# Attention weights transposed on VectorE in 32x32 blocks, with value products of four heads on 32x64 tiles

## The chip, the core and the metric

One core of a Trainium2 chip runs the whole program. TensorE (PE in the profile; PEld is its weight loads) multiplies matrices, VectorE (DVE), ScalarE (ACT) and GpSimd (POOL) work element by element, and SyncE (SP) issues most of the DMAs. SBUF is the on-chip memory of 128 partitions; PSUM takes the results of TensorE in eight banks of 128 x 512 float32. HBM is called DRAM here. The metric is the device time of one execution in microseconds, as a median of several runs. Beside it stands one profiled execution, from which all rows come.

## What is computed

One decoder layer over 512 tokens of width 1024: a token mixer of three parallel branches (RWKV-7, a sparse attention with three sub-branches called NSA, and sliding-window attention with sinks called SWA), gates, an output projection and a SwiGLU feed-forward part. The change touches the two attentions. Each has 8 query heads in 2 key groups (g), 4 heads (j) to a group, with 64 columns a head. What matters is:

```python
s = einsum('bgrqd,bgkd->bgrqk', q * HEAD_DIM ** -0.5, k) + rel_bias     # scores and a bias by distance
p = masked_softmax(s, mask)                                             # SWA has a sink in the denominator
o = einsum('bgrqk,bgkd->bgrqd', p, v)                                   # the value product
out = gate[0] * o_compressed + gate[1] * o_selected + gate[2] * o_window # NSA alone
```

For the 512 tokens all causal keys belong to the selected and to the window sub-branch, so both are causal attentions over 128 (i + 1) keys for the block i of 128 queries. The compressed sub-branch (`cmp`) has at most 31 keys. SWA has 128 keys for block 0 and 256 for the others.

## The kernel before

All products are in float32 precision. The dense projections split each operand into a high and a low part and do three products of 128x128 weights with 512 columns; such a set of three over 128 rows of the contraction is called a chunk, and eight chunks are a tile (a job). TensorE runs its instructions strictly in the order in which the program issues them. The attention is latency-bound by itself, so the program weaves it with dense tiles: at each step of the attention `fill(PT_ATT + n)` runs `FILL[PT_ATT + n]` chunks, two at each of 39 points (line 279).

The dense products are all recorded on L2318 (in `steps`, line 2288). When a tile begins (its first chunk), TensorE waits until the high parts of the whole tile are split (`w_hi`, line 2295). In the attention GpSimd makes these parts, a quarter of a tile (two chunks) at a time: a CAST for the high part (L777) and a subtraction for the low part (L808). In its loop (line 842) it first weighs step n - 1 and then splits up to `FILLED[PT_ATT + n] + 8` chunks, so it is ahead by about one tile.

The attention has 36 steps (`STEPS`, line 262). For each query block i there is a `cmp` step, then NSA steps for the selected (b = 0) and window (b = 1) sub-branches; after all four blocks come the SWA steps. A step covers both key groups, with two heads of each at up to 256 keys, and one head of each at 384 and 512 keys. What happens to step n, engine by engine:

- TensorE in iteration n: `qk(n)` (L2625 with split operands, L2630 for block 0, L2636 for `cmp`), the dense chunks, then `p_transpose(n - 2)` (recorded on L2332, a helper), then `pv(n - 3)` (L2683, and L2673 for `cmp`).
- VectorE: `scores(n)` adds the bias and takes the running extreme (L1809), `weights(n - 1)` takes the reciprocal (L1825), `first_half(n - 2)` copies one half of the transposed weights out of PSUM (L1832), then it evicts finished dense tiles.
- ScalarE: `exps(n)` (L1073), `second_half(n - 2)`, the other half of the copy (L1082), and `group_out`, which evicts the finished output of a block of 128 queries (L1086).
- GpSimd: `weigh(n - 1)` multiplies the weights by the reciprocal and the gate (L837, L839 for SWA, L828 for `cmp`), then the splits. Before the SWA steps it also writes the sink's column (L846).

The weights lie in EB as 128 queries by keys. TensorE transposes them in blocks of 128x128 into two PSUM banks, and VectorE and ScalarE copy them into PTB (keys by queries). A value product then takes 128 keys by 64 value columns (VT) as its stationary operand and one head's 128 queries as its moving columns; the two key groups go to the two column halves of the array. A float32 product leaves two records in the trace. EB has three buffers; two banks (R[4] and R[5]) take the outputs of query blocks in turn.

Of the kernel before, what the change touches and what calls it, by code (L numbers as in the profile page):

```python
# [24 lines left out]
F32 = mybir.dt.float32  # L25
# [236 lines left out]
STEPS = []  # L262

# [4 lines left out]

for _i in range(4):
    STEPS.append(("cmp", _i, (), 0))  # L270
    _nj = heads_per_step(P * (_i + 1))
    STEPS += [("nsa", _i, tuple(range(_j, _j + _nj)), _b) for _j in range(0, 4, _nj) for _b in range(2)]
NSA_STEPS = len(STEPS)
for _i in range(4):
    _nj = heads_per_step(min(_i + 1, 2) * P)
    STEPS += [("swa", _i, tuple(range(_j, _j + _nj)), 2) for _j in range(0, 4, _nj)]
# [15 lines left out]
ATT_JOB = NS0 + int(np.sum(_ends - 8 < FILLED[PT_ATT - 1] + 8))  # L292
assert all(j[3] == 8 for j in JOBS[NS0:MERGE0])
# [18 lines left out]
def build(nc, x, w_in, w_branch, w_out, w_gate, w_up, w_down, w2, a2, g2, ck1, ck2, cv1, cv2, sinks, rel_bias,  # L312
# [65 lines left out]
    YHI = at("YHI", 90, [P, 4, T], F32R)  # L378
# [3 lines left out]
    VHI = at("VHI", 90, [P, 4, T], F32R)  # L382
# [8 lines left out]
    VT = at("VT", 24, [P, 3, 4, P])  # L391
    SWQ = at("SWQ", 30, [P, 6, T])
    TBS = at("TBS", 42, [P, NH, 256])
    EB = at("EB", 50, [P, 3, 2, T + 8])
    PTB = at("PTB", 62.25, [P, 2, 2, T])
    TB = at("TB", 74, [P, NH, T])

    QHI, QLO = at("QHI", 90, [P, 4, T], F32R), at("QLO", 98, [P, 4, T], F32R)
    KHI = [at("KHI0", 124.5, [P, T], F32R), None, at("KHI1", 128.5, [P, T], F32R)]
    KLO = [at("KLO0", 130.5, [P, T], F32R), None, at("KLO1", 70.25, [P, T], F32R)]  # L400
    WQHI, WQLO = at("WQHI", 110.5, [P, 4, T], F32R), at("WQLO", 30, [P, 4, T], F32R)
    WKHI, WKLO = at("WKHI", 106, [P, T], F32R), Region(SSUM_AT).take("WKLO", [P, T], F32R)
    GATES = at("GATES", 90, [P, 15, T])
# [8 lines left out]
    small = Region(Z + int(118.5 * KB))  # L412
    HGT = small.take("HGT", [P, 4, 2 * NCMP])
    KCT = small.take("KCT", [P, NCMP])
    GLT = small.take("GLT", [P, 4, 3 * NH])
    CW2 = small.take("CW2", [P, 2, 2, C])
# [4 lines left out]
    VCZ = at("VCZ", 108.5, [P, 4, 2, C])  # L421
# [6 lines left out]
    MT = at("MT", 122, [P, 2, T])  # L428
    DSH2 = at("DSH2", 126, [P, 2, T])
# [59 lines left out]

    spilled = nc.dram_tensor("spilled", (len(SPILLED), P, T), F32, kind="Internal").ap()  # L490
# [8 lines left out]
    DB4 = [DB[0], DB[1], R[0], R[1]]  # L499

# [47 lines left out]
    def split_of(n):  # L548
# [36 lines left out]
    qk_mm, sc_ok, p_exp, rd_ok, p_ok, snk_ok, p_T, pt_dve, pt_act, pv_mm, o_ev = (sem(s) for s in (  # L585
        "qk_mm", "sc_ok", "p_exp", "rd_ok", "p_ok", "snk_ok", "p_T", "pt_dve", "pt_act", "pv_mm", "o_ev"))
# [86 lines left out]
    with block:  # L673
        @block.sync
        def _(sp):
# [5 lines left out]
            for n in range(FF0):  # L681
# [83 lines left out]
        def _(pool):  # L765
# [50 lines left out]
            pool.memset(VCZ[:, :, :, :], 0.0).then_inc(zero_ok, 1)  # L816
# [4 lines left out]
            def weigh(n):  # L821
# [8 lines left out]
                for g in range(2):  # L830
                    for jj in range(len(j)):
                        u = len(j) * g + jj
                        at0 = head_cols(n, jj, kind == "swa").start
                        e, rd = EB[:, n % 3, g, at0:at0 + keys_of(n)], STAT[:, n % 4, 2, u:u + 1]
# [7 lines left out]
            for n in range(NST + 3):  # L842
                if n < NST and STEPS[n][0] == "swa":
                    pool.wait_ge(p_T, n - 2)
                    js, w = STEPS[n][2], keys_of(n) + 1
                    pool.tensor_copy(EB[:, n % 3, :, 0:w * len(js)].rearrange("p g (j c) -> p g j c", c=w)[:, :, :, w - 1:w],  # L846
# [26 lines left out]
        def _(act):  # L873
# [164 lines left out]
            for b in range(2):  # L1038
                act.activation(VT[:, b, :, :], R[2 + b][:, :].rearrange("p (a b) -> p a b", a=4),
                               ACT.Copy).then_inc(vtok_ok, 1)  # L1040

# [3 lines left out]
            for i in range(1, 4):  # L1045
                tokens = slice(i * P, (i + 1) * P)
                act.activation(QHI[:, :, tokens], NQ[:, 0:4, tokens], ACT.Copy).then_inc(split_hi, 1)
# [10 lines left out]
            def exps(n):  # L1058
# [10 lines left out]
                for g in range(2):  # L1069
                    act.wait_ge(sc_ok, 2 * n + g + 1)  # L1070
                    for jj in range(len(j)):
                        u, cols = len(j) * g + jj, head_cols(n, jj, kind == "swa")
                        last = act.activation(EB[:, n % 3, g, cols], EB[:, n % 3, g, cols], ACT.Exp, scale=-1.0,  # L1073
# [3 lines left out]
            def second_half(n):  # L1077
                act.wait_ge(p_T, n + 1)
                if n >= 2:
                    act.wait_ge(pv_mm, n - 1)  # L1080
                w = keys_of(n) * max(1, len(STEPS[n][2]))
                act.activation(PTB[:, n % 2, 1, 0:w], R[3][:, 0:w], ACT.Copy).then_inc(pt_act, 1)  # L1082
# [6 lines left out]
            for n in range(NST + 4):  # L1089
                if n < NST:  # L1090
                    exps(n)
                if 2 <= n < NST + 2:
                    second_half(n - 2)
                if n - 4 in GROUP_END:
                    group_out(GROUP_END.index(n - 4))
# [283 lines left out]
        def _(dve):  # L1379
# [358 lines left out]
            for b in (0, 2):  # L1738
                dve.wait_ge(split_hi, 9 + b // 2)
                dve.tensor_tensor(KLO[b][:, :], NQ[:, 6 + b, :], KHI[b][:, :].bitcast(F32), ALU.subtract).then_inc(split_lo, 1)  # L1740
# [1215 lines left out]
```

## Time and profile before

| | us |
|---|---|
| median of 3 runs | 1001.78 (1001.76 to 1002.13) |
| span of the profiled execution | 999.8 |
| TensorE busy in it | 983.0 (98%) |
| VectorE, ScalarE, GpSimd busy | 692.9, 425.5, 452.3 |
| attention stage of it | 376.7 to 527.0 |

The span is from the first to the last instruction of one execution, the time is what the device reports for a whole one. Of the page, the share of each engine comes first, then the chain of work that ended last, then the groups of instructions. Records of one line are told apart by their tiles (`ps<-EB` and so on) and shapes; `64*64` is the part of the array that a product uses, rows by columns. Matmuls overlap, so the mean duration of one (some 0.27 us) is not what it costs in a row of many: that is read from the spacing of starts, or from the length of a piece of the chain.

### The profile page before, as it was taken

The page shows a single profiled execution, that of the slowest core. Times are in us where ns is not written, and L with a number is a line of the kernel's source. Part 1 is how long each engine was busy: PE and PEld are TensorE (multiplying, and loading weights), DVE is VectorE, ACT ScalarE, POOL GpSimd, SP SyncE. Part 2 cuts the span into 40 slices and gives each one's busy share as a digit, 9 for nine tenths or more (in the row PEclk, how much of TensorE's full clock was granted, in tenths as well). Part 3 has the DMA queues.
Part 4 walks back from the last instruction along what each step waited for, and adds up shares of the span by engine and source line. Part 5 has one row for each costly group of instructions (what it writes and reads, how often), then busy time and mean ns, then how long its engine had stood idle before and what let it go on. Part 6 is the DMA issues. An engine that isn't in the chain of part 4 may idle for free.

```text
span 999.8 us, 19627 instructions
## 1 busy us (share of the span) xinstructions
PE 983.0 (98%) x7920; PEld 799.7 (80%) x7920; DVE 692.9 (69%) x1160; ACT 425.5 (43%) x829; POOL 452.3 (45%) x511
## 2 busy tenths in 40 slices
PE   6999999999999999999999999999999999999997
PEld 5787777777777777777778888888889998888886
DVE  3799796565566956546556882269887865489987
ACT  4134432322314334546555444545444443345563
POOL 3366557254334766656683448446222234510000
PEclk9999999999999999999999999999999999999999
DMA  9345533122223564112113636433322333244452
GB/s 262 89 129 151 122 92 68 24 65 65 67 66 98 157 159 137 49 50 56 52 54 122 193 116 229 131 127 106 106 85 86 112 106 109 86 136 170 157 176 99
DMA packets 149459, 111.48 MB, mean 112 GB/s; under 512 B 21190, under 2 KB 132048, under 8 KB 149369
## 3 DMA queue, kind: packets, MB, share of 16 engines
q1 hardware_dynamic: 145644, 104.16, 35.7%
q10 hardware_dynamic: 3692, 6.07, 2.2%
q8 instruction: 63, 1.03, 0.4%
q14 instruction: 28, 0.22, 0.1%
q0 software_dynamic: 32, 0.00, 0.0%
HBM read 99.70 MB, written 10.52 MB: 110 GB/s over the span
## 4 chain that ended last, share of the span: by engine, by line
PE 86%; DVE 10%; issue 1%; DMA 1%; POOL 1%; ACT 1%; SPq 0%; DVEq 0%; ACTq 0%
PE ps L2318 33%; PE ps L2798 5%; PE ps L2797 5%; PE ps L2802 5%; PE ps L2332 4%; PE ps L2438 3%; PE ps L2683 3%; PE ps L2858 2%; PE ps L2860 2%; PE ps L2859 2%; PE ps L2625 2%; PE ps L2835 2%; PE ps L2832 2%; PE ps L2831 2%; DVE XF L1430 2%
## 5 line engine op out<-in xcount | busy, mean ns | idle before, releaser
L2318 PE MATMUL ps<-HLO,WHI 128*128 128x512 f32 x440 | 178.2, 405 | 0.4 <-issue 0.4
L2318 PE MATMUL ps<-HHI,WHI 128*128 128x512 f32 x440 | 175.5, 399 | 1.0 <-DVE HLO L1462 0.7
L773 POOL TENSOR_TENSOR WLO<-WRAW,WHI 128x1024 fp32r<-128x1024 f32 (+1 forms) x52 | 104.2, 2006 | 106.5 <-ACT WHI L888 106.5
L869 POOL TENSOR_TENSOR WLO<-WRAW,WHI 128x512 fp32r<-128x512 f32 x50 | 72.3, 1453 | 118.8 <-ACT WHI L1230 117.5
L2318 PE MATMUL ps<-HHI,WLO 128*128 128x512 f32 x440 | 118.1, 398 | 0.0
L777 POOL CAST WHI<-WRAW 128x256 fp32r<-128x256 f32 (+1 forms) x133 | 62.7, 472 | 106.5 <-PE ps L2318 106.3
L808 POOL TENSOR_TENSOR WLO<-WRAW,WHI 128x256 fp32r<-128x256 f32 x132 | 105.6, 800 | 10.7
L2318 PEld LDWEIGHTS ps<-HHI,WHI 128*128 128x128 f32 x440 | 82.6, 188 | 23.2 <-issue 4.7
L2318 PEld LDWEIGHTS ps<-HLO,WHI 128*128 128x128 f32 x440 | 82.6, 188 | 22.7 <-issue 5.1
L2318 PEld LDWEIGHTS ps<-HHI,WLO 128*128 128x128 f32 x440 | 80.5, 188 | 18.3 <-issue 1.4
L2798 PE MATMUL ps<-HLO,WHI 128*128 128x512 f32 x200 | 77.9, 389 | 0.0
L2797 PE MATMUL ps<-HHI,WHI 128*128 128x512 f32 x200 | 77.9, 389 | 0.0
L888 ACT ACTIVATE WHI<-WRAW 128x1024 fp32r<-128x1024 f32 (+1 forms) x51 | 43.5, 854 | 71.7 <-PE ps L2318 67.3
L1073 ACT ACTIVATE EB<-EB,STAT 128x257 f32<-128x257 f32 (+5 forms) x96 | 50.4, 526 | 49.5 <-DVE STAT L1809 42.3
L1230 ACT ACTIVATE WHI<-WRAW 128x512 fp32r<-128x512 f32 x69 | 43.0, 629 | 65.7 <-PE ps L2802 42.1
L2802 PE MATMUL ps<-HHI,WLO 128*128 128x512 f32 x200 | 53.5, 389 | 0.0
L837 POOL TENSOR_SCALAR EB<-EB,STAT,GLT 128x128 f32<-128x128 f32 (+3 forms) x64 | 38.6, 615 | 29.2 <-DVE STAT L1825 29.1
L2802 PEld LDWEIGHTS ps<-HHI,WLO 128*128 128x128 f32 x200 | 37.5, 188 | 7.8
L2797 PEld LDWEIGHTS ps<-HHI,WHI 128*128 128x128 f32 x200 | 37.6, 188 | 7.7
L2798 PEld LDWEIGHTS ps<-HLO,WHI 128*128 128x128 f32 x200 | 37.6, 188 | 7.7
L1832 DVE COPY PTB<-ps 128x512 f32<-128x512 f32 (+3 forms) x36 | 20.6, 572 | 32.2 <-PE ps L2332 32.2
L1809 DVE CUSTOM_DVE_ANT_0 EB<-ps,TB 128x128 f32<-128x128 f32 (+3 forms) x64 | 28.2, 488 | 19.2 <-PE ps L2625 16.9
(517 smaller groups left out, 2404.1 us busy)
## 6 DMA issues: line engine op xcount, KB each, us to landing
WRAW<-in_w_in SPq DMA_DIRECT2D x47, 512.0 KB, 4.4
WRAW<-in_w_gate SPq DMA_DIRECT2D x22, 512.0 KB, 3.8
WRAW<-in_w_up SPq DMA_DIRECT2D x22, 512.0 KB, 3.9
WRAW<-in_w_down SPq DMA_DIRECT2D x19, 512.0 KB, 3.4
spilled<-SQ SPq DMA_DIRECT2D x24, 256.0 KB, 2.4
GATES<-spilled SPq DMA_DIRECT2D x6, 768.0 KB, 4.8
WRAW<-in_w_in SPq DMA_DIRECT2D x16, 256.0 KB, 3.7
WRAW<-in_w_branch SPq DMA_DIRECT2D x32, 128.0 KB, 2.9
```

What stands on the lines that cost most here:

```text
L773: return pool.tensor_tensor(lo[:, 0:chunks, :], WRAW[:, n % NRAW, 0:chunks, :], hi[:, 0:chunks, :].bitcast(F32), ALU.subtract)
L777: return pool.tensor_copy(WHI[:, slot_of(n), k0:k1, :], WRAW[:, n % NRAW, k0:k1, :])
L808: lo = pool.tensor_tensor(WLO[:, slot_of(n), k:k + 2, :], WRAW[:, n % NRAW, k:k + 2, :], WHI[:, slot_of(n), k:k + 2, :].bitcast(F32), ALU. ...
L869: pool.tensor_tensor(lo, raw_half(item[1], item[2]), hi.bitcast(F32), ALU.subtract).then_inc(w_lo, 1)
L888: act.activation(split_of(n)[0][:, 0:width_of(n), :], WRAW[:, n % NRAW, 0:width_of(n), :], ACT.Copy).then_inc(w_hi, 1)
L1073: last = act.activation(EB[:, n % 3, g, cols], EB[:, n % 3, g, cols], ACT.Exp, scale=-1.0, bias=st[:, 0, u:u + 1], accum_out=st[:, 1, u:u ...
L1230: act.activation(item_slot(m)[0], raw, ACT.Copy).then_inc(w_hi, 1)
L2318: last = pe.matmul(DB[g % 2][:, :], (wlo if which == "low" else whi)[:, c, :], lo if which == "x_low" else hi, start=a == 0, stop=a == 3 * ...
L2332: return pe.transpose(dst, src, ident[0:n, 0:n])
L2797: pe.matmul(dst, hi[:, kk, :], HHI[:, k, :], start=k == 0, stop=False)
L2798: pe.matmul(dst, hi[:, kk, :], HLO[:, k, :], start=False, stop=False)
L2802: last = pe.matmul(dst, lo[:, kk, :], HHI[:, k, :], start=False, stop=k == 7)
```

## The change

- **Transposes.** `p_transpose` and the copies `first_half` and `second_half` go, and PTB with them. VectorE turns the weights where they lie, one instruction a step (`turned(n - 2)`): each 32x32 block is transposed in place, in EB (for `cmp` from ECB to ECBT).
- **Value products.** After that, partitions 32a to 32a + 31 hold 32 keys of each block of 32, for the 32 queries of quadrant a. So a value product has 32 rows: `V4` holds 32 keys by 64 columns, and the moving operand is 32 queries each of four heads, 128 columns. The four quadrants a write to four banks R[2] to R[5], the two groups to their two halves. All steps that make up four heads are one event, and `pv(e)` runs once for an event, three iterations after its last step.
- **Values.** The values have to lie in every quadrant: ScalarE copies them to VST, a DMA writes them to DRAM (`v_rows`), and four DMAs of 512 KB read them into V4 once for each quadrant, before the first NSA step's exps. The values of SWA go the same way later (`sv_rows`, eight DMAs from the queue of SP, which waits at `SINK_JOB`).
- **Outputs.** Four banks now take one query block, so `pv` of the next block waits for the eviction of the last (`o_ev`), which is four ScalarE instructions (128x128 each).
- **Dense chunks.** `FILL` in the attention is no longer 2 everywhere: 3 and 1 for events of two steps, 3, 2, 3 and 0 for events of four. The sum is still 78.
- **Buffers.** EB has seven slots with a table of who may write when (`HELD`). Many tiles move; the low part of the window keys is made a little later; loads of gates into the place of late tiles wait for the last eviction (`o_ev` 8).

```diff
+    EVENTS.append(tuple(range(n, len(STEPS))))
-PT_ATT = len(FILL); FILL += [2] * (NST + 3)
+PT_ATT = len(FILL)
+for _n in range(NST + 3):
+    _at = EVENTS[EVENT_OF[_n - 3]] if _n >= 3 else (0,)
+    FILL.append({1: (2,), 2: (3, 1), 4: (3, 2, 3, 0)}[len(_at)][_at.index(_n - 3) if _n >= 3 else 0])
...
+                if n == SINK_JOB:
+                    sp.wait_ge(v_out, 32)
+                    sp.wait_ge(sc_ok, 2 * HALF_DONE + 2)
+                    for h in range(2):
+                        for a in range(4):
+                            sp.dma_start(SV4[rows32(a), h, 0, :, :], sv_rows.rearrange("(h c r) n -> h r c n", h=2, r=32)[h])\
+                                .then_inc(v4_in, 16)
...
-                        sp.wait_ge(qk_mm, NST)
+                        sp.wait_ge(*((qk_mm, NST) if d < 4 else (o_ev, 8)))
...
+            act.wait_ge(v_out, 16)
+            for a in range(4):
+                act.dma_start(V4[rows32(a), :, :, :, :].rearrange("p b k c n -> p (b k c) n"),
+                              v_rows.rearrange("b (k r) n -> r (b k) n", r=32)).then_inc(v4_in, 16)
...
             def group_out(o):
-                act.wait_ge(pv_mm, GROUP_END[o] + 1)
-                act.activation(O[:, 1 + o // 4, :, P * (o % 4):P * (o % 4) + P],
-                               R[4 + o % 2][:, :].rearrange("p (a b) -> p a b", a=4), ACT.Copy).then_inc(o_ev, 1)
+                act.wait_ge(pv_mm, EVENT_OF[GROUP_END[o]] + 1)
+                for a in range(4):
+                    t0 = P * (o % 4) + 32 * a
+                    last = act.activation(O[:, 1 + o // 4, :, t0:t0 + 32],
+                                          R[2 + a][:, 0:P].rearrange("p (j t) -> p j t", j=4), ACT.Copy)
+                last.then_inc(o_ev, 1)
...
-            def first_half(n):
...
+            def turned(n):
+                dve.wait_ge(p_ok, n + 1)
...
+                w = keys_of(n) + (STEPS[n][0] == "swa")
+                p = EB[:, SLOT[n], :, 0:w * len(STEPS[n][2])].rearrange("p g (j c) -> p g j c", c=w)[:, :, :, 0:keys_of(n)]
+                dve.transpose(p, p).then_inc(pt_ok, 1)
...
-            def p_transpose(n):
...
-            def pv(n):
+            def pv(e):
+                n = EVENTS[e][0]
...
+                pe.wait_ge(pt_ok, EVENTS[e][-1] + 1)
+                if opens and o:
+                    pe.wait_ge(o_ev, o)
...
+                for k in range(kb):
+                    t = i + 1 - kb + k
+                    for r in range(4):
+                        at0 = P * k + 32 * r
+                        for a in range(4):
                             for g in range(2):
+                                values = V4[rows32(a), b, t, r, half[g]] if kind == "nsa" else SV4[rows32(a), t // 2, 0, 4 * (t % 2) + r, half[g]]
+                                p = EB[rows32(a), slots[0]:slots[-1] + 1:apart, g, 0:w * len(j)]
+                                p = p.rearrange("p s (j c) -> p s j c", c=w)[:, :, :, at0:at0 + 32]
+                                last = pe.matmul(R[2 + a][half[g], 0:P], values, p, start=opens and k == 0 and r == 0,
+                                                 stop=k == kb - 1 and r == 3, skip_group_check=True)
...
-                if 2 <= n < NST + 2:
-                    p_transpose(n - 2)
-                if n >= 3:
-                    pv(n - 3)
+                if n - 3 in EVENT_AT:
+                    pv(EVENT_AT[n - 3])
```

## Rows read from the trace of the kernel before

**Rows 1.** The page: span, and busy us (share) xinstructions of the engines.

```profile
span 999.8 us, 19627 instructions
...
PE 983.0 (98%) x7920; PEld 799.7 (80%) x7920; DVE 692.9 (69%) x1160; ACT 425.5 (43%) x829; POOL 452.3 (45%) x511
```

**Rows 2.** Attention stage: length, busy us (x) per engine, PEclk, DMA share, GB/s.

```profile
376.00:527.00 151.00, 150.73 (x1290) 116.72 (x1290) 82.92 (x313) 76.36 (x243) 102.33 (x189) 1.00 0.23 64
```

**Rows 3.** Chain (start us, us, what), one step of 512 keys.

```profile
466.23 0.91 PE ps L2625 x6
467.13 1.59 PE ps L2318 x6
468.72 0.87 PE ps L2332 x8
469.60 1.02 PE ps L2683 x16
```

**Rows 4.** Chain, value products of a step of 384 keys.

```profile
440.98 0.81 PE ps L2683 x12
```

**Rows 5.** TensorE groups, 370 to 560 us: shapes xcount | busy, mean ns | idle.

```profile
L2683 PE MATMUL ps<-PTB,VT 128*64 128x128 f32 x432 | 30.6, 280 | 0.0
...
L2332 PE MATMUL ps<-CONP,EB 128*128 128x128 f32 x216 | 28.8, 272 | 0.0
```

**Rows 6.** Timeline of TensorE (start, us) in a burst on four 64x64 tiles (RWKV).

```profile
206.07 0.22 PE L2449 MATMUL ps<-MASK,AM 64*64 64x64 f32 x1
206.08 0.22 PE L2450 MATMUL ps<-AM,MASK 64*64 64x64 f32 x1
206.09 0.22 PE L2449 MATMUL ps<-MASK,AM 64*64 64x64 f32 x1
206.09 0.22 PE L2450 MATMUL ps<-AM,MASK 64*64 64x64 f32 x1
206.13 0.22 PE L2449 MATMUL ps<-MASK,AM 64*64 64x64 f32 x1
```

**Rows 7.** VectorE groups in the attention stage.

```profile
L1832 DVE COPY PTB<-ps 128x512 f32<-128x512 f32 x18 | 12.4, 691 | 20.4 <-PE ps L2332 20.4
...
L1745 DVE TENSOR_TENSOR QLO<-NQ,QHI 128x512 fp32r<-128x512 f32 x1 | 1.2, 1219 | 0.0
```

**Rows 8.** Chain around a SWA step at which TensorE waits.

```profile
495.98 0.93 PE ps L2625 x12
...
497.42 0.40 DVE EB L1809
...
498.83 2.16 POOL EB L839 x4
501.00 0.35 POOL WHI L777
...
501.39 0.96 PE ps L2318 x3
```

**Rows 9.** GpSimd groups in the attention stage.

```profile
L808 POOL TENSOR_TENSOR WLO<-WRAW,WHI 128x256 fp32r<-128x256 f32 x41 | 31.5, 767 | 3.4
...
L837 POOL TENSOR_SCALAR EB<-EB,STAT,GLT 128x512 f32<-128x512 f32 x16 | 12.6, 796 | 10.6 <-DVE STAT L1825 10.6
...
L846 POOL COPY EB<-MISC 128x4 f32<-128x4 f32 x8 | 1.5, 191 | 0.0
```

**Rows 10.** Timeline: one CAST beside VectorE's SBUF subtractions, one without.

```profile
369.79 1.28 DVE L1740 TENSOR_TENSOR KLO<-NQ,KHI 128x512 fp32r<-128x512 f32 x2
...
370.45 0.88 POOL L777 CAST WHI<-WRAW 128x256 fp32r<-128x256 f32 x1 [2.08 <-PE ps L2318]
...
378.70 0.40 POOL L777 CAST WHI<-WRAW 128x256 fp32r<-128x256 f32 x1 [2.23 <-PE ps L2318]
```

**Rows 11.** DMA issues: xcount, KB each, median us to landing.

```profile
WRAW<-in_w_in SPq DMA_DIRECT2D x47, 512.0 KB, 4.4
```

**Rows 12.** Timeline of ScalarE: the values leave PSUM.

```profile
366.32 1.09 ACT L1039 ACTIVATE VT<-ps 128x512 f32<-128x512 f32 x2 [1.67 <-PE ps L2332]
```

More of the change, by code:

```diff
@@ L415, in build @@
     GLT = small.take("GLT", [P, 4, 3 * NH])
+    ECBT = Region(small.at).take("ECBT", [P, 2, 4, 32])
     CW2 = small.take("CW2", [P, 2, 2, C])
@@ L1751, in _ @@
             dve.tensor_copy(KCT[:, :], R[1][:, 0:NCMP])
-            dve.wait_ge(zero_ok, 1)
-            for j in range(4):
-                ins = dve.tensor_copy(VCZ[32 * j:32 * j + NCMP, j, :, :],
+            link(dve.memset(VC4[:, :, :], 0.0))
+            for a in range(4):
+                ins = dve.tensor_copy(VC4[32 * a:32 * a + NCMP, :, :],
                                       R[1][0:NCMP, 128:256].rearrange("p (a b) -> p a b", a=2))
@@ L1838, in _ @@
                     scores(n)
+                if n == EVENTS[3][0]:
+                    keys_low(2, klo1_ok)
                 if 1 <= n < NST + 1:
@@ L2619, in qk @@
                     k = (KHI[2 * b], KLO[2 * b]) if kind == "nsa" else (WKHI, WKLO)
-                    pe.wait_ge(split_lo, 18 + i if kind == "nsa" else 22 + i)
+                    part = slice((i - 1) * P, i * P) if kind == "nsa" else tokens
+                    pe.wait_ge(split_lo, 17 + i if kind == "nsa" else 21 + i)
+                    if b == 1 and i == 1:
+                        pe.wait_ge(klo1_ok, 1)
                 for jj in range(len(j)):
@@ L2624, in qk @@
                             for g in range(2):
-                                last = pe.matmul(R[g][:, head_cols(n, jj)], q[a][half[g], j[jj], tokens], k[b_][half[g], keys],
+                                last = pe.matmul(R[g][:, head_cols(n, jj)], q[a][half[g], j[jj], part], k[b_][half[g], keys],
                                                  start=a + b_ == 0, stop=a == 1)
@@ L2670, in pv @@
                 if kind == "cmp":
-                    for m in range(4):
+                    for a in range(4):
                         for g in range(2):
-                            last = pe.matmul(bank[half[g], m * P:(m + 1) * P], VCZ[:, m, g, :], PTB[:, n % 2, g, 0:P],
-                                             start=m == 0, stop=False, skip_group_check=True)
-                else:
-                    kb = keys_of(n) // P
-                    if kind == "swa" and n == NSA_STEPS:
-                        pe.wait_ge(vtok_ok, 4)
-                    for jj in range(len(j)):
-                        to = head_cols(n, jj).start
-                        for k in range(kb):
-                            for g in range(2):
-                                last = pe.matmul(bank[half[g], j[jj] * P:(j[jj] + 1) * P], VT[:, b, i + 1 - kb + k, half[g]],
-                                                 PTB[:, n % 2, g, to + k * P:to + (k + 1) * P],
-                                                 start=opens and jj == 0 and k == 0, stop=k == kb - 1, skip_group_check=True)
+                            last = pe.matmul(R[2 + a][half[g], 0:P], VC4[rows32(a), g, :], ECBT[rows32(a), g, :, :],
+                                             start=True, stop=False, skip_group_check=True)
```

164 lines of the change are left out of this document (92 added, 72 removed).

## The prediction

> **What bounds the kernel now.** The page first: TensorE is busy 983.0 of 999.8 us [rows 1]. That alone doesn't tell whether its work or somebody else's sets the pace, so next comes the table of windows for the attention: 150.73 of 151 us busy on TensorE, 82.92 on VectorE, 76.36 on ScalarE, 102.33 on GpSimd, at a granted clock of 1.00, that is 2.4 GHz [rows 2]. Then the chain through that stage: it stays on TensorE, step after step in one pattern of score product, six dense products, transposes, value products, 0.91 + 1.59 + 0.87 + 1.02 = 4.39 us [rows 3]. It leaves TensorE at three places only; one is shown: TensorE reaches the first chunk of a dense tile before GpSimd has split it [rows 8]. So the stage is TensorE's by issue order, and GpSimd, at 68%, is the next in line.
>
> **What goes from TensorE.** The transposes: 216 records [rows 5] and two more in each of the four compressed steps, 224. One costs 0.87 / 8 = 0.109 us [rows 3]. 224 x 0.109 = 24.4 us, all on the path.
>
> **What the value products cost afterwards.** Their length now: 16 records in 1.02, 12 in 0.81 [rows 3, 4], so four records take 0.21, and with the two column halves at work side by side a pair of records takes 0.105 to 0.109 and a burst has some 0.15 us on top. 432 records [rows 5] are 216 pairs, 23.5 us. The change makes of each product of 128 rows four of 32 rows with the same 128 columns: 1728 records, in sets of eight on eight different tiles. If the eight run side by side, there are 1728 / 8 = 216 sets of 0.109, again 23.5 us. No row shows eight tiles. The nearest row is the RWKV burst: four records on four 64x64 tiles start within 0.02 us, and the next four 0.06 us after the first [rows 6]. Four tiles do run at once, and records go in every 0.007 us or so; eight with their weight loads would need 0.054 us of the 0.109. I take 23.5 us. The ends: 0.06 / 4 = 0.015 us a record, which is 25.9; and no more than four at a time, 1728 / 4 x 0.109 = 47.1.
>
> Twelve events take the place of 32 bursts (NSA and SWA), each with 0.15 us on top: 20 x 0.15 = 3.0 less. The compressed branch has four bursts of 8 products, 16 records, on the same shape, so 1.02 each [rows 3]; on eight tiles a burst is 2 x 0.109 + 0.15 = 0.37, so 4 x 0.65 = 2.6 less. TensorE's work falls by 24.4 + 3.0 + 2.6 = **30.0 us**, from 150 to 120 in this stage.
>
> **Where the others stand then.** VectorE loses a copy of up to 512 elements (0.69 us [rows 7]) a step and gets a transposition of up to 1024. No row shows that instruction. From below, two elements in the time of one of the copy: 0.69; from above twice the slowest 512-element row, 2 x 1.22 = 2.44 [rows 7]. I take 1.3, near twice the copy less its fixed part, since it is one instruction of one operand. With four score instructions of 0.40 [rows 8] a SWA step has 1.6 + 1.3 and some 0.4 of small work, 3.3 us, against 0.93 + 1.59 + 1.02 = 3.5 of TensorE: it fits. The Trainium skill (Vector Engine (DVE) Microarchitecture Reference, § 3.8 The reshape front-end and per-opcode configuration) states one element per cycle and lane for this transposition; at 0.96 GHz that is an estimate of 1.07 us plus a fixed part, within those ends, and no row here shows it. ScalarE loses its copy and gets four small evictions for one large, at 51% of the stage; nothing waits for that as long as the next block's first value product comes a dense fill later, as it does.
>
> GpSimd keeps its work: 102.33 us [rows 2] in 120 is 85%. A SWA step has 2.16 for the weights [rows 8], 0.19 for the sink's column and one quarter tile, 0.40 + 0.77 [rows 9, 10]: 3.5 us, just TensorE's new 3.5. That is where the gain is partly given back, and the place can be named: the first chunk of a dense tile needs the whole tile's high parts, and the last quarter of them is cast in GpSimd's iteration before, behind the weighing, which waits for VectorE's scores. In [rows 8] that runs from the end of the score product, 495.98 + 0.93 = 496.91, to the dense product at 501.39: 4.5 us. Before, TensorE had 4.4 us of other work in between and waited almost nothing. Adding up the dealt list from the 215 chunks that are done before it, seven of the stage's ten tiles start at the first chunk of a fill (iterations 12, 16, 20, 24, 28, 32 and 36), and in between lie one fill and a score product: nine dense products are 0.96 + 2 x 0.63 = 2.2 us (three take 0.96, six 1.59 [rows 3, 8]), with the score product 3.1. Two such places are in steps of two heads (12, 32): 4.5 - 3.1 = 1.4 each. The last (36) has no score product in between: 4.5 - 2.2 = 2.3. With one head the weights take 2 x 0.80 [rows 9] and two scores are gone, so the path is some 3.8 us: against 3.1 it is 0.7 late (24, 28), against a fill of two chunks some 1.0 (16), and behind the last compressed step, whose many small VectorE instructions come in front, some 2.4 (20). Sum: 2.8 + 2.3 + 1.4 + 1.0 + 2.4 = 9.9, taken as **9**. It can be 3, if GpSimd runs further ahead than I read, or 15.
>
> **What else is added.** The copies of the values: out in one DMA of 512 KB, back in four of them. By the weight loads of this size (4.4 us each [rows 11]) that is 4.4 and then 4.4 to 17.6 us, from 367.4, when ScalarE has evicted the values [rows 12], so they land between 376 and 390. Their first user is the value product in iteration five; the stage begins at 376.7 and a step takes some 2.7 us there by the terms above with small blocks, so that is at about 390. Cost 0 to 1. ScalarE waits for the first copy (372) with its exps queued behind, but the first of those needs scores of the stage, after 376.7. The eight loads for SWA hold SP's queue, with the last weight tiles of the stage behind them; those tiles are used five steps later or more: 0, and some 2 us if that lead is gone. The gate loads now wait for the last eviction, with branch weights behind them on SP; the third of them comes late in the merge, so 0. GpSimd's clearing of the padded values goes, VectorE's clearing of a smaller one comes, both beside dense products. I put 1 us for all this. The uneven dealing moves no work; what it does is in the paragraph above.
>
> **Sum.** 30.0 - 9 - 1 = 20. Span 999.8 - 20 = 980. The runs' median is 2.0 above the span of the profiled execution, so **982**.
>
> **Rivals.**
> A, *GpSimd is slowed by the transposition.* A CAST took 0.88 us beside VectorE's subtractions from SBUF to SBUF, and 0.40 without [rows 10]. The transposition too reads and writes SBUF only, about 1.3 us in each of 32 steps; if GpSimd moves at half speed meanwhile, it loses 0.65 x 32 = 21 us and has 123 in a stage of 120. It is the pace then, with the waits for VectorE that it has anyway, at some 137 us: a gain of 13, 989. Against it: those rows have two operands in SBUF, the transposition has one. A transposition near 2.4 us ends in about the same place, with SWA steps of 4.4 on VectorE.
> B, *four tiles at a time.* 47.1 for 23.5: 23.6 more on TensorE, and the waits for GpSimd mostly go. 30.0 - 23.6 - 2 = 4.4: 997. The four of [rows 6] are all that is shown, but nothing there says that five can't be. The Trainium skill has a rule that ends close by (TensorE: Matmul & The Clock Gate, § Wait — 56ns, not 53.3ns?): starts of matmuls never come closer than about 25 ns. 1728 of them would be 43.2 us, 19.7 more than now. By [rows 6] four starts fall within 20 ns and a full round of four takes 60, so this trace doesn't follow that floor, and I give it no more than B has.
> C, *slower: pairs.* A float32 product is two records. If its second record goes in right behind the first on the same tile, the first of the next tile runs beside it and never more than two do: 1728 / 2 x 0.109 = 94.2, that is 70.7 more. 30 - 70.7 = -40.7: 1042. It decides from 1728 records in 23.5 + 30 us, 31 ns a record or 3.5 tiles at once. For it: the value products now do run in pairs. Against: they have but two tiles, and on four tiles, float32 too, four start at once [rows 6].
> That the change doesn't do what it says has no room here: the transposes can't stay in TensorE's list.
>
> **Chances.** Forecast 0.56 (973 to 989, by 3 to 15 us of waits), A 0.16 (986 to 996), B 0.12 (992 to 1004), C 0.16. Faster by over 0.2% (2 us, about what a measurement of this kernel can tell from no change): 0.56 + 0.16 + half of B, 0.78; within it 0.06; slower 0.16, from C. The range holds forecast, A and most of B: up to 999; below, all waits gone gives 1001.8 - 30 - 2, so 969.
>
> **What would show it.** No records of L2332 on EB, 1728 records of the value products in 32x64 tiles, eight starts about every 0.11 us (0.22 under B, two under C). Bursts of 3.6 us for an event of 512 keys. Waits of TensorE for WHI from GpSimd at starts of dense tiles, 1 to 2.4 us each, about seven. VectorE's transposition at 1.3 us for 1024 elements. CASTs beside it at 0.40, not 0.88. Value products that wait for VectorE in front, or a stage not between 125 and 136 us, would make the sum wrong.

## The result, and the profile after

The changed kernel takes 993.38 us (median of four runs, 990.72 to 997.73) where the kernel before takes 1001.92: a ratio of 0.9919, with a 95% interval of 0.9895 to 0.9943. It is 8.5 us faster. The forecast was 20 us faster. The four executions took 990.72, 992.81, 993.96 and 997.73 us at mean granted TensorE clocks of 1.000, 0.996, 0.996 and 0.991.

The profiled execution has a span of 992.1 us, 7.7 less than that of before [rows 1]; it is itself 993.96 us long. Here are the first lines of its page:

```profile
span 992.1 us, 21639 instructions
...
PE 960.4 (97%) x8992; PEld 776.8 (78%) x8992; DVE 706.1 (71%) x1161; ACT 411.0 (41%) x817; POOL 452.6 (46%) x510
```

The whole difference lies in the attention stage. The table of windows, with the columns of [rows 2], shows the stage and two stretches of it:

```profile
376.00:519.30 143.30, 127.22 (x2364) 93.27 (x2363) 97.51 (x315) 62.97 (x230) 102.20 (x188) 0.98 0.37 94
...
445.04:448.45 3.41, 3.41 (x9) 2.30 (x7) 2.32 (x7) 2.02 (x5) 2.19 (x5) 0.50 0.89 236
...
475.76:479.17 3.41, 3.41 (x9) 2.65 (x9) 2.53 (x6) 1.52 (x4) 1.73 (x3) 0.50 0.03 5
```

Where TensorE was busy 150.73 of 151 us [rows 2], it is now busy 127.22 of 143.30: it has lost 23.5 us of busy time and gained 15.8 of idle time. In the two short stretches the granted clock is 0.50, the level of 1.2 GHz, with TensorE busy throughout; before, it was 1.00 over the whole stage. The chain has these pieces of nine dense products there, which take 2.27 us elsewhere in the stage:

```profile
444.74 3.91 PE ps L2377 x9
...
475.91 3.80 PE ps L2377 x9
```

The waits of TensorE in the stage (engine, tile and line, what released it; us in all, times, longest) say who made it idle:

```profile
PE ps L2377 <- POOL WHI L820: 8.6, 8, 2.2
PE ps L2738 <- issue: 3.3, 4, 1.4
PE ps L2687 <- issue: 1.7, 1, 1.7
PE ps L2687 <- DVE ECB L1853: 1.1, 1, 1.1
PE ps L2692 <- DVE STAT L1860: 0.9, 1, 0.9
```

(Two more waits for VectorE, 0.5 us together, make that engine's share 2.5.) The first row is the one that the prediction had: tile starts that wait for GpSimd's high parts. The next two have no releaser. L2738 is the value product, and its four waits stand in the middle of the long bursts (a burst is the row of value products of one event); the fifth stands inside the score product (L2687) right behind one. TensorE's timeline (start, us, operation; in brackets the idle time before it) shows a burst of 64 records without a pause, one of 128, one of 192 with a pause, and the score product with the longest:

```profile
394.08 1.21 PE L2738 MATMUL ps<-EB,V 32*64 32x128 f32 x64
395.21 0.39 PE L2687 MATMUL ps<-KHI,QHI 64*128 64x256 f32 x2
...
416.61 0.40 PE L2377 MATMUL ps<-HLO,WHI 128*128 128x512 f32 x1
416.84 0.40 PE L2377 MATMUL ps<-HHI,WHI 128*128 128x512 f32 x1
417.17 2.10 PE L2738 MATMUL ps<-EB,V 32*64 32x128 f32 x128
419.19 0.44 PE L2687 MATMUL ps<-KHI,QHI 64*128 64x384 f32 x2
...
431.68 2.39 PE L2738 MATMUL ps<-EB,V 32*64 32x128 f32 x147
434.89 0.96 PE L2738 MATMUL ps<-EB,V 32*64 32x128 f32 x45 [0.82 <-issue]
...
475.16 0.50 PE L2687 MATMUL ps<-KLO,QHI 64*128 64x512 f32 x1 [1.68 <-issue]
```

From the first value start to the next product, 64 records take 1.13 us and 128 take 2.02. The difference is 0.89 us for 64 records, 13.9 ns each, and 0.24 us for each burst whatever its length.

What arrives while TensorE pauses can be read from the DMA table of a stretch. This is the row of the instruction queue for 432.00 to 433.45 (packets, MB, share), ahead of the pause that ends at 434.89:

```profile
q8 instruction: 1, 0.02, 6.0%
```

One packet of 16 KB. In the stage this queue has 18 such packets for 2364 + 2363 records of TensorE (products and weight loads), and before it had 10 for 1290 + 1290: that is 263 and 258 instructions to a packet. A value record comes with its weight load, so a burst of 192 records has 384 instructions. Each of the five pauses ends 1.39 to 1.53 us after such a packet has landed.

The start of the stage is late, too. ScalarE's timeline (answering [rows 12]):

```profile
367.73 0.37 ACTq L1084 DMA_DIRECT2D v_rows<-VST  x1
...
376.02 5.59 ACTq L1095 DMA_DIRECT2D V<-v_rows  x4
381.64 1.28 ACT L1113 ACT_TABLE_LOAD   x1 [10.78 <-issue]
382.94 0.25 ACT L1113 ACTIVATE ECB<-ECB 128x56 f32<-128x56 f32 x1
```

The copy of the values to memory, issued at 367.73, takes 8.3 us to land and lets ScalarE go on at 376.0, and then ScalarE is occupied for 5.59 us with issuing the four DMAs that read them back. The first exponential comes at 382.94; in the kernel before it came at 379.20. From 376 to 400 TensorE is idle for 2.3 us, in two waits: 0.92 for VectorE's STAT and 1.38 for WHI (one of the eight above). Before, it had none there.

### The profile page after: what moved, and what is told of

Read it like the earlier page. It is cut to its first block, busy times and chain, and to the rows that moved or that the text cites. A ratio compares the mean times of both kernels' runs of the same rounds, so it can differ in the third digit from the quotient of the medians.

```text
span 992.1 us, 21639 instructions
## 1 busy us (share of the span) xinstructions
PE 960.4 (97%) x8992; PEld 776.8 (78%) x8992; DVE 706.1 (71%) x1161; ACT 411.0 (41%) x817; POOL 452.6 (46%) x510
## 4 chain that ended last, share of the span: by engine, by line
PE 79%; DVE 12%; POOL 3%; issue 2%; DMA 2%; ACT 1%; ACTq 1%; DVEq 0%; SPq 0%
PE ps L2377 30%; PE ps L2850 5%; PE ps L2849 5%; PE ps L2854 5%; PE ps L2497 3%; PE ps L2738 3%; PE ps L2910 2%; PE ps L2911 2%; PE ps L2912 2%; PE ps L2887 2%; PE ps L2884 2%; PE ps L2883 2%; DVE XF L1476 2%; PE ps L2391 2%; DVE EB L1860 1%
## 5 line engine op out<-in xcount | busy, mean ns | idle before, releaser
L2377 PE MATMUL ps<-OHI,WHI 128*128 128x512 f32 x96 | 37.3, 389 | 0.0
```

Source lines behind the costliest of these rows:

```text
L2377: last = pe.matmul(DB[g % 2][:, :], (wlo if which == "low" else whi)[:, c, :], lo if which == "x_low" else hi, start=a == 0, stop=a == 3 * ...
```

## The experiments

The theory after the result: the 12.3 us that are missing from the forecast (20 less 7.7) went in places that the prediction had not named, namely pauses of TensorE at instruction fetches in long bursts, half clock behind stalls, and ScalarE's late start. The rivals: the uneven dealing of dense chunks loses them, or another engine, VectorE above all, has become late. All times below were measured beside the kernel before, which took 1001.5 to 1001.8 us.

**Dealing evenly again.**

```
-    FILL.append({1: (2,), 2: (3, 1), 4: (3, 2, 3, 0)}[len(_at)][...])
+FILL += [2] * (NST + 3)
```

> The changed kernel with one part of the change undone: two dense chunks in every step again, in place of 3,1 and 3,2,3,0; the value bursts stay whole, behind the step's two chunks. Theory (what is missing was lost in three places: 8.6 us of TensorE waits for GpSimd's high parts, which the uneven dealing makes; 5.0 us of pauses inside the long value bursts, at instruction fetches; 3.2 us at the halved clock after stalls): the eight waits for WHI go, the pauses stay, and a burst behind two chunks makes the long steps longer, which no engine feels: 6 us faster than the changed kernel, about 987 (984 to 990). Rival (the dealing pays, because a step with a 4 us burst and two chunks starves VectorE of scores and TensorE then waits for VectorE): 3 to 5 us slower than the changed kernel, 996 to 999, with new TensorE waits behind VectorE's scores.

Measured: 994.46 us, ratio 0.9926 (0.9911 to 0.9941), the same as the changed kernel. Neither side of the expectation held. TensorE's waits in its stage:

```profile
PE ps L2375 <- POOL WHI L818: 5.1, 4, 2.2
PE ps L2736 <- issue: 4.0, 5, 1.5
PE ps L2685 <- DVE STAT L1858: 2.9, 5, 1.5
PE ps L2685 <- issue: 2.0, 1, 2.0
```

The waits for GpSimd go from 8.6 to 5.1 us and not to nothing, and waits for VectorE's scores, 2.9 us, take the place of what went. So the uneven dealing makes a part of the waits for WHI at most (eight places become four), and by itself it brings nothing that could be measured. The pauses stay: 4.0 + 2.0 us.

**The burst cut in three, dealing even.**

```
+ parts = [divmod(4 * kb * x // 3, 4) for x in (1, 2)]
  for k in range(kb):
      ...
      for r in range(4):
          ...
          for a in range(4):
+             if a == 0 and (k, r) in parts:
+                 steps(1)
...
-                fill(PT_ATT + n)
+                if n - 3 not in EVENT_AT or n - 3 in CMP_STEPS:
+                    fill(PT_ATT + n)
```

> Even dealing as in the run before it, and the two dense chunks of a step that has a value burst stand inside the burst, after a third and after two thirds of its products, in place of ahead of it; the same instructions otherwise. Theory (the pauses of 0.2 to 1.4 us inside the long bursts are TensorE waiting for its instructions: a 512-key burst takes 512 of them in 4 us, and a fetch of 256 has just landed when each pause ends): a part has at most 192 instructions and six dense products stand behind it, so the pauses fall from 5.0 us to under 1, and the stretch at half clock behind one of them goes too: 5 to 8 us faster than even dealing alone, about 981. Rival (the pauses belong to the bursts themselves, to the wait for the transposed weights or to PSUM, not to fetching): they stay, same time as even dealing within 1 us.

Measured: 998.94 us, ratio 0.9977 (0.9966 to 0.9988), 4.5 us slower than even dealing alone. The pauses behave as the theory has it: of six only one is left. The same timeline around that one:

```profile
470.84 1.12 PE L2740 MATMUL ps<-EB,V 32*64 32x128 f32 x54
474.76 0.67 PE L2740 MATMUL ps<-EB,V 32*64 32x128 f32 x26 [2.79 <-issue]
```

and the instruction queue from 471.95 to 473.40, where a packet begins only as TensorE stops:

```profile
q8 instruction: 1, 0.02, 5.9%
```

But the price of a cut had been left out of the expectation. A burst has 0.24 us of its own, and its first record starts 0.33 us after the last dense one, where dense products follow each other at 0.23 (416.61, 416.84, 417.17 above). That is 0.34 us for each of 24 more parts, an estimate of some 8 us. The parts also come one or two dense chunks earlier than the whole burst did, and wait 4.1 us for VectorE's transposition. So this run shows that shorter bursts lose the pauses, and that cutting every burst costs more than it saves.

**GpSimd one step ahead.**

```
- split_upto(int(FILLED[PT_ATT + n]) + 8)
+ split_upto(max(int(FILLED[PT_ATT + n]) + 8, -(-int(FILLED[PT_ATT + n + 1]) // 8) * 8))
```

> The changed kernel with GpSimd's splitting let one step ahead: in each step it also finishes the tile whose first chunk falls in the next step, up to three chunks earlier than before. Theory: TensorE's eight waits for WHI at tile starts, 8.6 us together, fall to under 1.5 us and the time with them: 5 to 8 us faster than the changed kernel, about 987. Rival (GpSimd has no room: its multiplication of the weights comes later by the moved pieces, and VectorE's transposition and the value bursts wait for that): the waits move to the value bursts, within 2 us of the changed kernel.

Measured: 991.64 us, ratio 0.9895 (0.9879 to 0.9912). The waits did not move at all, so the run says nothing on what they cost:

```profile
PE ps L2377 <- POOL WHI L820: 8.5, 8, 2.2
```

The timeline of this kernel at one of them tells why:

```profile
442.71 1.31 POOL L879 TENSOR_SCALAR EB<-EB,STAT,GLT 128x384 f32<-128x384 f32 x2 [2.73 <-DVE STAT L1876]
...
443.96 0.40 POOL L820 CAST WHI<-WRAW 128x256 fp32r<-128x256 f32 x1
...
444.41 0.50 PE L2377 MATMUL ps<-HHI,WHI 128*128 128x512 f32 x1 [0.85 <-POOL WHI L820]
```

GpSimd's piece stands behind its multiplication of the weights, which waits 2.73 us for VectorE. The kernel before made TensorE transpose each step's weights and so kept it close to GpSimd; now TensorE waits for weights only sixteen times (twelve events and four compressed steps) and runs a step further ahead. By this reading one step of lead is used up, and two should do; the next run tries that.

**GpSimd two steps ahead.** The same line with `n + 2` for `n + 1`.

> The changed kernel with GpSimd's splitting let two steps ahead: in each step it also finishes the tile whose first chunk falls in the step after the next. One step of lead had left all eight waits in place (8.5 us), because TensorE, which no longer waits for every step's weights, stands a whole step ahead of GpSimd, whose pieces queue behind its multiplication of the step before. Theory: with two steps the waits fall under 2 us and the time by 5 to 8 us against the changed kernel, about 987. Rival (GpSimd has no room, the moved pieces make its multiplications late and the value bursts wait for VectorE's transposition instead): within 2 us of the changed kernel, 991 to 995.

Measured: 986.87 us, ratio 0.9852 (0.9838 to 0.9867), 6.5 us faster than the changed kernel. The waits:

```profile
PE ps L2738 <- issue: 5.5, 5, 1.7
...
PE ps L2687 <- issue: 1.4, 1, 1.4
...
PE ps L2377 <- POOL WHI L820: 0.4, 1, 0.4
```

8.6 us of waits for WHI become 0.4. Given back are 1.9 us by longer pauses at fetches (6.9 for 5.0) and 3.2 by waits for VectorE (5.7, in the rows left out, for 2.5); one stretch at half clock is left in place of two. The one execution of each at a mean clock of 1.000 says the same: 985.08 us here, 990.72 in the changed kernel. The theory held: the waits go, most of the time with them, and GpSimd had room for the pieces.

**The values' DMAs on SyncE's queue.** ScalarE's loop of four `act.dma_start` and its wait go; `sp.wait_ge(v_out, 16)` and the same four DMAs stand behind the weight tile `ATT_JOB + 1`.

> The changed kernel with the four DMAs that read the values back into 32 partitions issued from SyncE's queue, behind its next weight tile, in place of ScalarE's. Theory: ScalarE no longer spends 5.6 us (376.0 to 381.6) on issuing them ahead of the first exponentials, and the first steps come as early as in the kernel before (first exponential 379 in place of 383): 2 to 4 us faster than the changed kernel, about 990. Rival (the values then land too late for the first value burst, or SyncE's next weight tile is late by as much and TensorE's waits for WHI grow by it): within 1 us of the changed kernel or slower.

Measured: 990.88 us, ratio 0.9890 (0.9876 to 0.9905), 2.5 us faster than the changed kernel by the medians, as expected, but the two intervals overlap; its two executions at a mean clock of 1.000 took 988.87 and 990.63 us, the changed kernel's one 990.72. So the size of the gain is not shown. What it does is: TensorE's idle time from 376 to 400 falls from 2.3 to 0.4 us, and in the timeline the first exponential comes at 379.92:

```profile
379.92 0.25 ACT L1113 ACTIVATE ECB<-ECB 128x56 f32<-128x56 f32 x1 [7.32 <-DVE ECB L1853]
```

and SyncE has the 5.6 us:

```profile
376.22 5.60 SPq L758 DMA_DIRECT2D V<-v_rows  x4
...
384.63 0.43 SPq L754 DMA_DIRECT2D WRAW<-in_w_in  x1
```

The weight tile behind them is issued at 384.63 where it was 380.47, and no wait of TensorE grew by that (7.3 us for WHI, 8.6 in the changed kernel). Against that its profiled execution has three stretches at half clock in the stage, not two.

**Only the four long bursts cut, once.**

```
- 4: (3, 2, 3, 0)
+ 4: (3, 2, 2, 1)    # the last chunk stands in the middle of the burst
...
+ if kb > 2 and (k, r, a) == (kb // 2, 2 * (kb % 2), 0):
+     steps(1)
...
- fill(PT_ATT + n)
+ if not (n - 3 in EVENT_AT and len(EVENTS[EVENT_AT[n - 3]]) == 4):
+     fill(PT_ATT + n)
```

> The changed kernel with only its four long bursts (192 and 256 records) cut once in the middle, by one dense chunk taken from the step ahead (3,2,2,1 in place of 3,2,3,0). Theory (pauses at instruction fetches, 0.2 to 1.4 us in each long burst; a cut costs about 0.3 us, as the wait from the last dense start to the first value start grows from 0.21 to 0.33 us and the one behind the burst from 0.015 to 0.20): pauses fall from 3.3 us to under 1, the cuts cost 1.2 us: 1 to 3 us faster than the changed kernel, about 991. Rival (a fetch begins only when a block of 256 instructions is entered and takes 2.8 us to the first instruction, longer than burst part and chunk take together): the pauses stay, 1 to 2 us slower, about 995.

Measured: 992.10 us, ratio 0.9898 (0.9882 to 0.9915), 1.3 us faster than the changed kernel by the medians; by itself that is within the spread of the two. The pauses fall from 5.0 to about 2:

```profile
PE ps L2740 <- issue: 1.0, 2, 0.6
PE ps L2687 <- issue: 1.0, 1, 1.0
```

The first long burst of 256 records, 4.88 us from first to last start in the changed kernel, is now two of 128 with three dense products between them and no pause. The rival, that pauses stay, falls.

**Half the columns.** Two of the four heads are left out of every value product; the instructions are as many as before.

```
- p = EB[rows32(a), slots[0]:slots[-1] + 1:apart, g, 0:w * len(j)]
+ p = EB[rows32(a), slots[0]:slots[len(slots) // 2 - 1] + 1:apart, g, 0:w * len(j)]
...
- matmul(R[2 + a][half[g], 0:P], ...
+ matmul(R[2 + a][half[g], 0:P // 2], ...
```

> The changed kernel with 64 moving columns in place of 128 in every value product: two of the four heads are left out; the count of products is the same. The value records start every 14.4 ns inside an undisturbed burst (64 records in 0.94 us, 128 in 1.83). Theory A (the columns set the pace, and eight tiles side by side share it): 64 records take about 0.5 us; the short bursts fall to half, the long ones by less, as their instructions come no faster; 3 to 8 us faster than the changed kernel. Theory B (starting a record sets the pace): the 64-record bursts still take 0.9 us, and the time is within 1.5 us of the changed kernel.

Measured, in one execution: 993.75 us, the time of the changed kernel. But theory B does not hold for that: the bursts are shorter. The timeline (the burst of 128 records that took 2.02 us, and the one of 192 that had a pause of 0.82):

```profile
417.04 1.59 PE L2738 MATMUL ps<-EB,V 32*64 32x64 f32 x128
418.57 0.44 PE L2687 MATMUL ps<-KHI,QHI 64*128 64x384 f32 x2
...
431.04 1.82 PE L2738 MATMUL ps<-EB,V 32*64 32x64 f32 x147
434.09 0.75 PE L2738 MATMUL ps<-EB,V 32*64 32x64 f32 x45 [1.24 <-issue]
```

128 records take 1.53 us with 64 columns, so the columns set part of the pace, not half and not none. In the long burst the first 147 records are 0.57 us shorter and the pause is 0.42 longer: TensorE resumes 3.05 us after the start of the burst, 3.21 in the changed kernel. All the pauses of this kind together are 7.4 us here (5.2 and 2.2) for 5.0, and that, with more time at half clock (0.991 for 0.996 in the mean clock), eats what the shorter bursts give. A faster burst only waits longer for its instructions.

The packets and pauses of six kernels (the changed one, even dealing, three parts, two parts, two steps ahead, half the columns) fit this without exception: 27 pauses, each ending 1.19 to 1.59 us after a 16 KB packet of the instruction queue had landed. The six other kernels with these bursts have 25 more, at 1.21 to 1.60 us. What decides when a packet begins no run shows.

**The three edits together** (SyncE's queue, two steps ahead, long bursts cut once).

> The changed kernel with three edits together: the values' DMAs on SyncE's queue (alone 2.5 us faster), GpSimd two steps ahead, the four long bursts cut once. By the theory that each takes a loss of its own off the path: 2.5 + 6 + 2 = 10.5 us faster than the changed kernel, about 983 (980 to 987). Rival (another engine, VectorE by its scores and transpositions, 97 of 143 us busy in the stage, is late next): 988 to 990, with TensorE's idle time behind VectorE's scores.

Measured: 984.34 us (983.74 to 984.64), ratio 0.9828 (0.9813 to 0.9842): 9.0 us faster than the changed kernel, where the three alone add up to 10.3. It beats both kernels. Its stage in the table of windows:

```profile
376.00:512.00 136.00, 128.03 (x2375) 93.54 (x2374) 97.52 (x317) 63.88 (x235) 102.16 (x189) 1.00 0.40 100
```

and TensorE's waits in it:

```profile
PE ps L2687 <- DVE STAT L1860: 2.0, 3, 1.0
PE ps L2740 <- DVE EB L1889: 2.0, 3, 0.9
PE ps L2740 <- issue: 1.7, 3, 0.6
PE ps L2687 <- DVE ECB L1853: 1.1, 1, 1.1
PE ps L2687 <- issue: 0.7, 1, 0.7
```

The clock is 1.00 throughout, and what is left is 5.1 us of waits for VectorE and 2.4 of pauses.

**Two of the three**, the long bursts whole.

> The changed kernel with the values' DMAs on SyncE's queue and GpSimd two steps ahead, its long bursts whole. The two edits were worth 2.5 and 6.5 us alone, and all three together 9.0. Theory (the cuts still take away pauses when the other two are in): 1 to 2 us slower than the three together, 985.5 to 986.5, with one or two stretches at half clock behind the pauses. Rival (what the pauses cost is slack that the next engine gives or takes): the same as the three together, 984 to 985.

Measured: 985.62 us, ratio 0.9835 (0.9821 to 0.9850), 1.3 us slower than all three. That is in the direction of the theory, but the two intervals overlap, so that the cut pays is likely and not shown. The half clock that was expected behind the pauses did not come in the profiled execution: its clock is 1.00 in the stage, with pauses as long as 1.7 us. That execution is the fastest of the four (983.73 us, at a mean clock of 0.999); two of the others have 0.998 and 0.997, where all three edits have 0.999 to 1.000, so half clock is not excluded there.

**Without VectorE's transpositions.**

```
- dve.transpose(p, p).then_inc(pt_ok, 1)
+ dve.transpose(p[:, 0:1, 0:1, 0:32], p[:, 0:1, 0:1, 0:32]).then_inc(pt_ok, 1)
```

> The changed kernel with VectorE's transpositions of the attention weights cut to one 32x32 block each, in place of 512 to 1024 columns: the waits and their order stay, some 30 us of VectorE's work are left out, and the value products read weights that are not transposed. Theory, and the prediction's step (VectorE has room, 97.5 us of work in a stage of 143, and its transpositions lie beside TensorE's work): 0 to 2 us faster than the changed kernel, about 992. Rival (VectorE's added work is on the path, by TensorE's waits for scores and for transposed weights): 5 to 9 us faster, 984 to 988. On GpSimd: if the transposition slows its work, its casts of 128x256, 434 ns each in the changed kernel, fall by a tenth or more; if not, they stay.

Measured: 988.88 us, ratio 0.9878 (0.9862 to 0.9894), 4.5 us faster than the changed kernel, between the two expectations. TensorE's waits for GpSimd are as before, 8.8 us, and those for VectorE fall by 0.5 only (2.5 to 2.0). What did go, in the profiled execution, is the half clock (1.00 in the stage) and part of the pauses (3.5 for 5.0). This execution took 987.96 us, the changed kernel's one at a mean clock of 1.000 took 990.72: 2.8 us are left that the clock does not explain, by one execution of each. GpSimd's casts fall from 434 to 397 ns, under a tenth.

**All three edits, and without the transpositions.**

> The three edits together (values' DMAs on SyncE, GpSimd two steps ahead, long bursts cut), and VectorE's transpositions cut to one 32x32 block each, so that their work is left out. Alone, leaving them out made the changed kernel 4.5 us faster, while TensorE's waits for VectorE fell by 0.5 us only; its stretches at half clock (3.2 us) and some of its pauses at fetches went. Theory 1 (VectorE's work itself is on the path): the three edits leave 5.1 us of TensorE waits for VectorE, and most of these go: 980 to 981. Theory 2 (the 4.5 us were half clock and pauses, of which the three edits have none and 2.4 us left): 983 to 985.

Measured: 978.75 us, ratio 0.9771 (0.9754 to 0.9787), 5.6 us faster than the three edits alone, although this execution has a stretch at half clock again. TensorE's waits for VectorE:

```profile
PE ps L2687 <- DVE ECB L1853: 1.1, 1, 1.1
PE ps L2687 <- DVE STAT L1860: 0.3, 1, 0.3
```

Theory 1 holds: with the other losses gone, VectorE's transpositions stand on the path with some 5 us, by 3.7 us of waits that this kernel hasn't (5.1 less 1.4). How the 4.5 us of the run before divide between VectorE's work, the pauses and the clock, these runs do not tell.

## Why the prediction was wrong

The saving was read rightly in the main; the sum left out what a burst of 512 instructions needs beside tiles to run on, took the clock as given, and put nothing for ScalarE's start.

- *What goes from TensorE.* No record of L2332 on EB is left, and there are 1280 + 448 = 1728 value records. The four compressed bursts take 0.41 us each on the chain, as against 0.37. Right.
- *Eight tiles at once.* 13.9 ns a record against 0.109 / 8 = 13.6, and 0.24 us for each burst against 0.15: 1728 x 0.0139 + 12 x 0.24 = 26.9 us against 25.3. The choice between the ends was right; the term was 1.6 us too low, most of it the fixed part. Rivals B and C fall. So does the floor of 25 ns between starts that the Trainium skill gives (TensorE: Matmul & The Clock Gate, § Wait — 56ns, not 53.3ns?): on eight tiles 128 records went through in 2.02 us.
- *Where the step failed.* "If the eight run side by side" asked only which tiles are free, not whether the instructions are there, and "Bursts of 3.6 us for an event of 512 keys" was worked out as if they were. The two bursts of 256 records span 4.88 and 5.35 us between their first and last starts. Pauses at fetches make **5.0 us** of TensorE's idle time; how much of that comes back when they go is not shown, as cutting the long bursts gave 1.3 us, within the spread. The value bursts of before, of at most 16 records, have no pause, but its trace could have given a warning: TensorE has three pauses of some 0.37 us each without a releaser there, ending at 176.4, 181.4 and 216.1 in the RWKV part (L2318 is a dense product, L2438 one of RWKV's small ones), and each ends 1.45 to 1.59 us after a packet of the same queue has landed.

```profile
PE ps L2438 <- issue: 0.7, 2, 0.4
...
PE ps L2318 <- issue: 0.4, 1, 0.4
```

- *The clock.* The sum took 1.00 from [rows 2] for a stage in which TensorE never stopped. In one where it stops 16 us, it got half clock twice. Nine dense products took 3.91 us on the chain in place of 2.27, and 3.80 the second time: **3.2 us**. The executions agree: the profiled one took 993.96 us, the one at a mean clock of 1.000 took 990.72.
- *The waits for GpSimd.* Forecast 9, measured 8.6 in eight places. The queue that was named is right: the last piece behind the weighing, which waits for VectorE. That the sums agree is in part luck. The seven starts that were named waited 6.8 us, where the prediction adds up 9.9: iterations 32 and 36 nearly as foretold (1.30 and 2.22), 28 not at all, 12, 16 and 20 less, 24 more. Two starts that were not named, in iterations 4 and 8, add 1.8. Even dealing keeps 5.1 us of the waits, so it is not starts at the first chunk of a fill alone that wait.
- *ScalarE's start.* That "the first of those needs scores of the stage, after 376.7" was priced at nothing. The copy out took 8.3 us and not 4.4 and released ScalarE at 376.0, not 372, and the issue of the four DMAs, 5.59 us on ScalarE's own queue, was not counted at all. It makes TensorE idle for **2.3 us** from 376 to 400, and 0.4 are left in the run that moved them.
- *VectorE.* 1024 elements were taken at 1.3 us. This kernel's row for the transposition of 1024 elements is below; the Trainium skill's rule (Vector Engine (DVE) Microarchitecture Reference, § 3.8 The reshape front-end and per-opcode configuration), by which the estimate was 1.07 us and a fixed part, agrees with it. That it "fits" beside TensorE held for SWA steps on the average, not for the waits in front of long bursts: some 5 us once the rest is gone.
- *Rival A.* The casts went from 397 ns before to 434, 40 of them, so 1.5 us of GpSimd's time in all, and the weighing did not change (613 ns against 615). GpSimd was busy 102.20 us as against 102.33 [rows 2]. It falls.

```profile
L1889 DVE STREAM_TRANSPOSE EB<-EB x32: 680/1213/1248, 387.4 to 514.2; 128x1024 f32<-128x1024 f32 x18, 128x768 f32<-128x768 f32 x8, 128x512 f32<-128x512 f32 x6
```

(Shortest, median and longest in ns; 18 of the 32 have 1024 elements, so the median is one of theirs.)

The missing 12.3 us, by the terms of the sum. TensorE's busy time fell by 23.5 us and not by 30.0, which is 6.5 short: 3.2 of clock, 1.6 of records and bursts, 0.2 of compressed bursts, and some 1.5 that no row here explains. Its idle time grew by 15.8 and not by 10: 8.6 of waits for GpSimd where 9 were forecast, 5.0 of pauses and 2.5 of waits for VectorE where 1 was put for everything else, less the 0.3 of before. ScalarE's start is no further term: its 2.3 us stand among the waits for GpSimd (1.4) and for VectorE (0.9). What is shown by runs: the pauses come with instruction fetches and shrink when bursts are cut; two steps of lead for GpSimd take its waits away and bring 6.5 us. That moving ScalarE's DMAs and cutting the long bursts pay is likely, and not shown run by run; together with the lead they bring 9.0. The half clock's price is read from rows and executions; what brings it on is open, since a kernel with stalls as long (the pair of edits) had none in its profiled execution.

## What to carry to other kernels

When a matrix product is split into many small ones, count its instructions and not only its columns: look at whether the bursts outrun the instruction queue, and put something with few instructions between the long ones, but not into the short ones (cutting every burst lost 4.5 us; cutting the four long ones gave 1.3, within the spread). Look for short pauses without a releaser in bursts that the kernel already has. An engine that is freed from waiting runs further ahead, so what others prepare for it must be given that much more lead. Count the issue of a DMA on the engine that issues it, above all ahead of a stage's first instruction.

## What the runs showed of the hardware

- Eight tiles of 32x64 take a float32 record every 13.9 ns with 128 columns. With 64 columns 128 records take 1.53 us in place of 2.02, so a record has a cost beside its columns.
- TensorE's instructions arrive in packets of 16 KB, some 260 to a packet, and where it has paused for them it resumes 1.2 to 1.6 us after one has landed. In the changed kernel's stage there are 18 such packets, 10 before.
- A transposition of 128x1024 float32 in 32x32 blocks, in place in SBUF, takes 1.21 us on VectorE and hardly slows GpSimd.
- Four DMAs of 512 KB, each into 32 partitions, occupied the issuing engine for 5.6 us, on ScalarE and on SyncE alike, where the weight tiles of the same size next to them took 0.4 to 1.3.
